# TensorE's second pack of experts moves into the loop of the middle packs, and the path for many tokens behind that loop

**Profiler page.** How to read it: one execution, slowest core, us unless ns; L and a number is a source line. 1 busy time by engine, 2 the same in 40 slices (tenths; PEclk the granted TensorE clock), 3 DMA queues, 4 the chain that set the end, 5 groups by cost and what they waited for, 6 DMA issues and landing times.

```text
span 682.4 us, 7657 instructions
## 1 busy us (share of the span) xinstructions
PE 532.1 (78%) x3295; PEld 323.8 (47%) x3295; DVE 209.6 (31%) x443; ACT 68.8 (10%) x141; POOL 49.4 (7%) x78
## 2 busy tenths in 40 slices
PE   8999999999999999897857583483576548249685
PEld 7888888888888565452242140140123114014242
DVE  5999997969513133010000000010000001000002
ACT  4010000002011132110100000010001000001003
POOL 5121111111200021000000000000000000000000
PEclk9999999999999999999869695797879669688999
DMA  8981804274079999999999999999999999999994
GB/s 334 421 367 40 330 1 144 104 278 174 42 315 424 374 335 379 461 435 431 431 428 427 427 430 434 438 434 434 434 430 434 430 434 442 434 442 417 411 426 197
DMA packets 13118, 242.33 MB, mean 355 GB/s; under 512 B 1697, under 2 KB 2081, under 8 KB 5794
## 3 DMA queue, kind: packets, MB, share of 16 engines
q1 hardware_dynamic: 12656, 240.35, 83.8%
q10 hardware_dynamic: 434, 1.58, 0.6%
HBM read 240.88 MB, written 1.05 MB: 355 GB/s over the span
## 4 chain that ended last, share of the span: by engine, by line
DMA 49%; PE 47%; DVE 1%; SPq 1%; issue 0%; ACT 0%; POOL 0%; PEldq 0%; DVEq 0%
DMA all_slots<-in_middle 40%; PE bank L1364 28%; PE bank L1656 8%; DMA all_slots<-in_last_third 6%; PE bank L1483 4%; DMA all_slots<-in_mix 3%; PE bank L1701 2%; PE bank L1725 1%; PE bank L1353 1%; PE bank L1445 1%; PE bank L1458 1%; PE bank L1772 1%; PE bank L1507 0%; SPq L472 0%; PE bank L1735 0%
## 5 line engine op out<-in xcount | busy, mean ns | idle before, releaser
L1364 PE MATMUL bank<-all_slots 128*128 128x256 f32 x896 | 196.0, 380 | 0.4 <-DMA all_slots<-in_mix 0.4
L1364 PEld LDWEIGHTS bank<-all_slots 128*128 128x128 f32 x896 | 169.5, 190 | 26.4 <-issue 1.3
L1647 PE MATMUL bank<-all_slots,work_region 128*32 128x512 f32 x758 | 91.7, 633 | 60.4 <-DMA all_slots<-in_middle 59.0
L1656 PE MATMUL bank<-all_slots,work_region 128*32 128x512 f32 x384 | 56.1, 750 | 48.2 <-DMA all_slots<-in_middle 48.2
L1647 PEld LDWEIGHTS bank<-all_slots,work_region 128*32 128x32 f32 x758 | 24.9, 116 | 120.2 <-DMA all_slots<-in_middle 64.3
L1275 DVE TENSOR_TENSOR work_region<-work_region,bank 128x512 f32<-128x512 f32 x8 | 8.2, 1030 | 180.9 <-PE bank L1647 149.6
L1656 PEld LDWEIGHTS bank<-all_slots,work_region 128*32 128x32 f32 x384 | 13.9, 135 | 86.4 <-DMA all_slots<-in_middle 46.3
L1280 DVE COPY work_region<-bank 128x512 f32<-128x512 f32 x7 | 4.8, 692 | 124.6 <-PE bank L1656 109.0
L1599 PE MATMUL bank<-work_region,h_region 128*128 128x128 f32 x224 | 29.5, 288 | 8.5 <-issue 8.5
L1599 PEld LDWEIGHTS bank<-work_region,h_region 128*128 128x128 f32 x224 | 28.7, 205 | 12.2 <-issue 12.2
L1483 PE MATMUL bank<-all_slots,work_region 128*128 128x512 f32 (+2 forms) x80 | 29.2, 512 | 0.0
(11 more groups left out here) (229 smaller groups left out, 435.0 us busy)
## 6 DMA issues: line engine op xcount, KB each, us to landing
all_slots<-in_mix SPq DMA_DIRECT2D x16, 2048.0 KB, 10.2
all_slots<-in_first SPq DMA_DIRECT2D x9, 2048.0 KB, 15.5
all_slots<-in_middle SPq DMA_DIRECT2D x4, 1024.0 KB, 7.7
all_slots<-in_last_slices SPq DMA_DIRECT2D x1, 4096.0 KB, 40.2
all_slots<-in_last_slices SPq DMA_DIRECT2D x2, 2048.0 KB, 46.9
all_slots<-in_last_left SPq DMA_DIRECT2D x2, 2048.0 KB, 37.2
all_slots<-in_first SPq DMA_DIRECT2D x3, 768.0 KB, 7.1
all_slots<-in_mix SPq DMA_DIRECT2D x4, 512.0 KB, 6.9
```

What stands on the lines that cost most here:

```text
L1364: ins = MM(dst, w[:, k, n * P:(n + 1) * P], rhs[:, k, :], start=k == 0, stop=k == kn - 1)
L1647: ins = MM(bank[to][quarter(e), at:at + n], xT[:, k, quarter(e)], wt, start=k == 0, stop=k == KD - 1)
L1656: ins = MM(bank[2 + h][quarter(e), :], actT[:, c, quarter(e)], of_expert[e][:, D * c + 512 * h:D * c + 512 * h + 512], start=c == 0, stop= ...
```

**Starting point.**

| what | value |
|---|---|
| median of 3 runs | 685.58 us (684.46 to 686.6) |
| the profiled execution's own time | 684.13 us |
| its span in the trace | 682.4 us |
| TensorE busy | 532.1 us (78%) |
| VectorE / ScalarE / GpSimd busy | 209.6 / 68.8 / 49.4 us |
| moved by DMA | 242.33 MB, mean 355 GB/s |
| mean granted clock of TensorE | 0.906 |
| chain that ended last | DMA 49%, PE 47% |
| of it, transfers of the middle packs' weights | 40% |
| transfer rate from 382 to 440 us (one middle pack) | 433 GB/s, DMA share 1.00 |

**Task.**

```python
h2 = rms_norm(x, norm_ffn)
pg = softmax(h2 @ w_route_group + b_route_group)             # 4 groups, top 1
le = h2 @ w_route_expert + b_route_expert                    # 8 experts in it, top 2
weights = pg_top * pe_top
for e in range(32):
    a = silu(h2 @ w_gate[e]) * (h2 @ w_up[e])                # 1024 -> 512
    out = out + combine[:, e:e + 1] * (a @ w_down[e])        # 512 -> 1024
x = rms_norm(x + out, norm_final)
```

**Modification.** On TensorE the loop starts one pack earlier (packs two to seven). The gate products stand twice in its body, each behind a test of the loop's count: one copy with the second pack's views, one with those of the ring. The gain's spreading, the load of the count and the path for many tokens follow the loop and stand before the last pack. On the other engines, which unroll their packs, the load of the count and their own path for many tokens also move to before the last pack, and with them the load of the final gain.

```diff
-OVER_AT = 2
+OVER_AT = PACKS - 1
...
             for pk in range(OVER_AT):
                 expert_pack(0, pk + 1, gate_used(pk), routing=pk == 0)
-                if pk == 1:
+                if pk == OVER_AT - 1:
                     for h in range(2):
                         act.wait_ge(fin_psum, h + 1)
...
-            def whole_pack(o, done, units, loaded_of, gate_row=None):
+            def whole_pack(o, done, units, loaded_of, gate=None):
...
                 for i in range(2):
-                    whole_gate_up(o, done, i, loaded_of(i), gate_row if i == 0 else None)
+                    if gate is not None and i == 0:
+                        gate()
+                    else:
+                        whole_gate_up(o, done, i, loaded_of(i))
...
             def loaded_in_turn(pk):
                 def of(i):
+                    since = 2 if i == 0 else 1
...
-                    for v in range(units_before(OVER_AT) + PACK * i, units_before(OVER_AT) + PACK * i + PACK):
+                    for v in range(units_before(since) + PACK * i, units_before(since) + PACK * i + PACK):
                         if transfer_of(v)[0] == v:
-                            pe.wait_ge(slots[slot_of(v)][1], pk * 16 + 16 * (landings(slot_of(v), v) - OVER_AT))
+                            pe.wait_ge(slots[slot_of(v)][1], pk * 16 + 16 * (landings(slot_of(v), v) - since))
...
+            def middle_pack(pk):
+
+                def gate():
+                    with pe.If(pk < 2):
+                        pe.wait_ge(head_in, 16 * HEAD_PIECES)
+                        whole_gate_up(0, pk + 1, 0, second_loaded(0), second_gate_row)
+                    with pe.If(pk > 1):
+                        whole_gate_up(0, pk + 1, 0, loaded_in_turn(pk)(0))
+                whole_pack(0, pk + 1, expert_units, loaded_in_turn(pk), gate)
...
             first_pack()
-            pe.wait_ge(head_in, 16 * HEAD_PIECES)
-            whole_pack(0, OVER_AT, expert_units, second_loaded, second_gate_row)
+            with pe.Fori(1, PACKS - 1) as pk:
+                middle_pack(pk)
             spread_gain()
             pe.wait_ge(most_ready, 1)
             most_r = pe.value_load(most[0:1, 0:1], min_val=0, max_val=T)
             with pe.If(most_r > SLOTS):
                 over_experts()
                 pe.sem_inc(over_done, 1)
-            with pe.Fori(OVER_AT, PACKS - 1) as pk:
-                whole_pack(0, pk + 1, expert_units, loaded_in_turn(pk))
             last_gate_up()
             last_down()
```

More of the change, by code:

```diff
@@ L1798, in second_loaded @@
             def second_loaded(i):
-                first = units_before(OVER_AT - 1) + PACK * i
+                first = units_before(1) + PACK * i
                 return [slots[expert_loaded(first + e)][0] for e in range(PACK)]
+            def middle_pack(pk):
[6 more added lines that the diff above has]
+                whole_pack(0, pk + 1, expert_units, loaded_in_turn(pk), gate)
             def over_experts():
```

**Predicted.** From the second pack on, weight transfers bound the kernel, not TensorE. An 11.4 us delay before the last pack, less 4.5 us absorbed, left some 6.9 us; less 1 us, 685.6 + 5.9 = 691.5 us, range 687.0 to 696.5 us.

**After the run.** The kernel now needs 1.3% more time.

The changed kernel took 694.37 us (692.71 to 695.37), the kernel before 685.71 us beside it (683.17 to 686.6): the ratio is 1.0131, with a 95% interval of 1.0115 to 1.0148, or 8.7 us slower. The profiled execution took 693.34 us with a span of 691.6 us.

What follows compares the result with a forecast made beforehand.

Steps and rivals of the forecast that it cites:

- the middle gives nothing: Middle packs: two count tests and a jump per pass stay hidden behind weight transfers; 0 us in either direction.
- the pause moves to the last pack: Before the last pack's gather: 10.5 us from first gain product to gather, 8.55 us of it with nothing running.
- the 1 us: Taken off the remaining 6.9 us, since part of the 8.55 us may belong to setting up the loop, now elsewhere.
- the step from the gather to the first gate product: Last pack: the gather, slow after the pause, needs 7.3 us to the first gate product.
- What the last pack absorbs: Last pack: its own waits for transfers absorb 3.29 + 1.16 = 4.5 us of the 11.4 us delay.
- the pause of 8.55 us between the second and the third pack was mostly the loop's entry: Rival: about 3 us stand before the last pack, absorbed by waits; time stays 685.8 us; within 0.3% had chance 0.12.
- the clock stays low through the last pack's products: Rival: the gap before the last pack leaves the clock low in its products; 695 us or more; no separate chance.

**Why the prediction was right, and what it missed.**

The forecast was 691.5 us with a range of 687.0 to 696.5 us, and 694.37 us were measured, inside the range and 2.9 us above the forecast.

**The main cause.** The loss is the time in which TensorE fetches the code behind the jump over the unused path, now laid where only the last pack's short waits for weights can hide it. The jump's test took 5.9 us of TensorE's sequencer, and a second stop for code took 4.26 us a few instructions on. With the body of that path left out, so that the jump goes over one instruction, the test took 0.22 us and the kernel 684.4 us instead of 694.4 us, level with the kernel before at 685.0 us. That it is code that is waited for rests on two things: a packet of 16 KB on the instruction queue lay in each of the two stops, and more code that never runs, put ahead of the last pack, removed the second stop.

**That the middle gives nothing** was right. The prediction held that two tests and a jump in every pass hide behind the weights. The tests took 0.07 to 0.23 us each, TensorE still waited 10.58 us for the up weights in a pass, and the last middle pack's down products began at 614.00 us, against 614.56 us before. With the second pack written out again and the path left behind the loop, the kernel took 690.59 us; with the tests in the loop and a longer unused path it took 690.58 us: the tests cost nothing that shows. The lines are the two tests of the count (L1809, L1812) and the loop's own jump (L1836) after the change:

```profile
L1809 PEldq COMPARE_BRANCH  x6: 94/208/213, 306.5 to 572.9; - x6
L1812 PEldq COMPARE_BRANCH  x6: 72/73/228, 311.1 to 573.2; - x6
L1836 PEldq COMPARE_BRANCH  x6: 76/208/226, 331.9 to 623.4; - x6
```

**That the pause moves to the last pack** was right, and its size nearly so. The prediction took 10.5 us from the gain product to the next gather out of the place between the second and the third pack, and 1 us off. Measured were 635.73 - 626.25 = 9.5 us, so the number came out. That was in part luck: the reason given for the 1 us, the loop's entry, is not borne out. With the unused path emptied, the pause was 2.01 us in the kernel before, with a loop's entry in it, and 1.82 us in the changed kernel, without one. The test itself took 5.9 to 6.7 us in the four kernels that have the long path, and with the second pack written out again or the path made longer the step from the gain product to the gather took 10.0 and 10.3 us. So most of the 1 us is that scatter, and not a part that stayed behind.

**The term that was mis-sized is the step from the gather to the first gate product.** The prediction took 7.3 us for it. Measured were 648.71 - 635.73 = 13.0 us, of which 4.26 us are the second stop for code. It was not foreseen, since between the second and the third pack, where the terms were read, there is none. It hangs on where the code happens to lie: 24 more calls of the product at the end of the path that never runs took it away, and the kernel from 694.4 to 690.6 us. With them the step took 7.45 us, close to the 7.3 us of the prediction, and the value that was forecast, 691.5 us, is near that of this kernel.

**What the last pack absorbs** was put at 4.5 us of a delay of 11.4 us. Counted from the last middle pack's down products, its first gate product came 34.71 - 19.44 = 15.3 us later than in the kernel before, and its last adding product 70.27 - 60.53 = 9.7 us later, so 5.5 us were absorbed: the prediction had left out two waits for weights, of 0.90 and 0.28 us, that stand near the end of the kernel before. After that the transfers are no limit any more, and each further microsecond counts in full: the second stop put off the first gate product by 34.71 - 30.90 = 3.8 us and the last adding product by 70.27 - 66.46 = 3.8 us.

**The rivals that it named** fell. One was that the pause of 8.55 us between the second and the third pack was mostly the loop's entry: the entry and the load of the count fit into 2.01 us together. The other was that the clock stays low through the last pack's products: its granted value was 1.00 from 648.7 us on.

**The clock.** In the 13.0 us from the gather to the first gate product, the granted clock was 0.54 of full speed, that is, mostly the lower level of 1.2 GHz; ahead of it TensorE had run nothing for 7.50 us. The table of stretches of the changed kernel:

```profile
614.00:622.60 8.60, 8.45 (x64) 2.12 (x64) 0.07 (x1) 0.60 (x1) 0.00 (x0) 0.83 0.97 419
622.60:635.70 13.10, 5.58 (x12) 2.10 (x12) 1.47 (x3) 1.19 (x2) 0.00 (x0) 0.80 0.96 411
635.70:648.70 13.00, 7.74 (x34) 7.42 (x35) 0.69 (x1) 1.15 (x3) 0.00 (x0) 0.54 0.98 418
648.70:669.70 21.00, 19.94 (x173) 9.58 (x173) 1.05 (x1) 1.19 (x2) 0.00 (x0) 1.00 1.00 423
```

The columns are the stretch, its length, busy time of PE, PEld, DVE, ACT and GpSimd with their instructions, the granted clock, the DMA share and GB/s. Without the long jump the granted clock was 1.00 there, and the same gather took 637.57 - 632.53 = 5.0 us from its start to the first gate product. So of the 8.0 us between 13.0 and 5.0 us, 4.26 us are the second stop and 3.7 us come with the lower clock that follows the pauses. From 648.7 us on the clock was full again.

What stays open is why one fetch takes 4 to 6 us, while only 0.02 MB are moved. The packet in the first pause took 1.1 us itself and began over 3 us after the test, so most of the stop is not the moving. It waited in front of engines that were 96% busy with weights, but no run had the same jump at a time when the DMA engines were idle, so that the weights delay it is a reading and not shown.

**What to carry to other kernels.**

A jump over a large block that never runs is not free, and its price is put where the jump stands: keep such a block where a longer wait covers it, or move its body off the straight way (that was not tried here). Before moving a pause that the profile calls "issue", look up the instruction of the sequencer in it; its duration tells a jump (here 5.9 to 6.7 us) from a short branch (0.2 us) and from a register load (0.5 us). A difference of some microseconds between two kernels whose executed instructions are the same can be the position of their code, so an edit should not be judged by it (here 694.4 against 690.6 us).

**What the runs showed of the hardware.**

- A test of TensorE's sequencer took 0.07 to 0.25 us wherever the profile shows no fetch with it, and 5.9 to 6.7 us when it went over the path for many tokens. The Trainium skill, page "Runtime: NRT & Kernel Launch", section "Instruction fetch mechanics", states that code is fetched in blocks of 16 KiB and that a taken branch to a target outside the window held forces a fetch before the engine goes on. By that rule, the trace agrees: one packet of 16 KB on the instruction queue (19 of them make 0.31 MB in the whole trace) inside each of the two pauses, and none from 625 to 637 us where the jump was short.
- The length of a jump alone does not set its price. The loop's jump back goes over more code (a whole pack and a second copy of the gate products) than the jump over the unused path (one pack), and it took 0.23 us at most.
- The five passes of the loop after its first, with both copies of the gate products in the body, ran from 322 to 632 us with no packet on the queue that carried code in the two pauses, so the loop's code was not fetched again in each pass. Where TensorE ran straight code, from 74.5 to 191.9 us, 118 to 131 of its products passed from one packet to the next; so a body with some 300 products fills more than two packets, by an estimate from these counts, and that much code stayed held.
- A second stop of 4.26 us came ten gather products behind the jump's target, and 48 added products of dead code removed it. A second packet came in every kernel with the long jump before the last pack; without the stop it lay at 643 to 644.5 us, while the gather ran on. That a block's end was met there before its successor had been fetched fits this; it was not measured at more positions.
